# Conditioning weights summed along rows instead of down columns, projection fills moved to later slots, and one ScalarE operation for an input gate

### What is the reference?

```python
mod = jnp.einsum('bd,de->be', jax.nn.silu(c), w_ada[l]) + b_ada[l]       # 1024 -> 3072
shift, scale, gate = jnp.split(mod, 3, axis=-1)
h = rms_norm(x, norm_pre[l]) * (1.0 + scale[:, None, :]) + shift[:, None, :]
proj = jnp.einsum('bsd,de->bse', h, w_in[l])                             # 2048 x 1024 -> 3072
xa, ga, q, k, v, gb = jnp.split(proj, SPLIT_IDX, axis=-1)                # 512 columns each
xa = causal_depthwise_conv(xa, conv_w[l], conv_b[l])
ya = rg_lru(xa, ...) * jax.nn.silu(ga)      # r, i: sigmoids of block-diagonal 64x64 products; linear scan
ya = rms_norm(ya, norm_rec[l])
...                                          # rotary on q, k; attention with three dilations; yb
mix = jnp.einsum('bse,ed->bsd', jnp.concatenate([ya, yb], axis=-1), w_out[l])
x = x + gate[:, None, :] * rms_norm(mix, norm_post[l])
```

### Which lines change?

- The shift and scale parts of w_ada come transposed from the host, as 16 tiles of 128 output columns by 1024 inputs. TensorE spreads the row c over the partitions (`spread_c`), ScalarE takes its Silu, and VectorE multiplies each tile by it and sums along the row in one operation, which leaves one column of shift or scale per tile. The sum of the running accumulator over partitions on TensorE (`ada_columns`) goes.
- x is loaded ahead of the w_ada tiles; the angle work of the rotary moves ahead of the sums. For the first chunk ScalarE normalises x and evacuates all eight hT blocks, each as its column of shift and scale is there, and `in_proj_first` runs seven of the eight accumulation steps of xa and ga before it waits for the last block.
- w_lru of the later groups, w_q, x of the next chunk and w_v are loaded in that order behind w_ada.
- FILL: slots 0 to 3 hold 0, 3, 1 and 4 blocks (before 4 each), slots 4 to 15 hold 56 (before 48). The normalisation of the later chunks moves from slots 0, 2, 4 to 2, 4, 6, their transposes from 1, 3, 5 to 3, 5, 7, behind the first two fills and the rotary transposes of the slot.
- In the first five slots (PLAIN) the input gate's halves stay in their own partitions, and one operation of ScalarE takes both out of PSUM in place of two.
- The block-diagonal weights are stored 64 columns wide.

```diff
-
-
-FILL = [[("q", 2 * s), ("v", 2 * s), ("q", 2 * s + 1), ("v", 2 * s + 1)] for s in range(6)]
-FILL += [[("v", 12), ("q", 12), ("v", 13), ("v", 14)], [("v", 15), ("q", 13), ("q", 14), ("q", 15)]]
-FILL += [[("k", 0), ("k", 1), ("k", 2)]]
-FILL += [[("k", 3 + 3 * s), ("g", 2 * s), ("k", 4 + 3 * s), ("g", 2 * s + 1), ("k", 5 + 3 * s)] for s in range(4)]
-FILL += [[("k", 15), ("g", 8), ("g", 9)]]
-FILL += [[("g", 10 + 3 * s), ("g", 11 + 3 * s), ("g", 12 + 3 * s)] for s in range(2)]
+SM_CARRY, SM_ONE, SM_SSP, SM_STDP, SM_RSTDP, SM_POSF, SM_SP, SM_HB, SM_LNH, SM_B1, SM_RAW, SM_HI = 84, 88, 96, 112, 128, 144, 160, 164, 172, 173, 181, 197
+
+
+
+FILL = [[], [("q", 0), ("q", 1), ("q", 2)], [("q", 3)], [("v", 0), ("v", 1), ("v", 2), ("v", 3)]]
+FILL += [[("q", 4), ("v", 4), ("q", 5), ("v", 5)], [("q", 6), ("v", 6), ("q", 7), ("v", 7), ("q", 8)]]
+FILL += [[("v", 8), ("q", 9), ("v", 9), ("q", 10)], [("v", 10), ("q", 11), ("v", 11), ("v", 12), ("v", 13)]]
+FILL += [[("q", 12), ("v", 14), ("q", 13), ("v", 15), ("q", 14)], [("q", 15), ("k", 0), ("k", 1)]]
+FILL += [[("k", 2 + 3 * s), ("g", 2 * s), ("k", 3 + 3 * s), ("g", 1 + 2 * s), ("k", 4 + 3 * s)] for s in range(4)]
+FILL += [[("k", 14), ("k", 15), ("g", 8), ("g", 9), ("g", 10)], [("g", 11), ("g", 12), ("g", 13), ("g", 14), ("g", 15)]]
 NS = 16
+PLAIN = range(5)
 
 QK = [f for slot in FILL for f in slot if f[0] in "qk"]
 QKI = {f: i for i, f in enumerate(QK)}
-XN_SLOT = {0: 1, 2: 2, 4: 3}
-XT_SLOT = {1: 1, 3: 2, 5: 3}
+XN_SLOT = {2: 1, 4: 2, 6: 3}
...
 GN_SLOT = 12
 
-GATE_PART = {6: (0, 1), 7: (2,), 9: (3, 4), 10: (5, 6), 11: (7,)}
+GATE_PART = {7: (0,), 8: (1,), 9: (2, 3, 4), 10: (5, 6), 11: (7,)}
 NORM_SLOT = {9: 0, 13: 1, 15: 2}
 
...
 
-        o_wada = [o_QT, o_QT + 2048, o_V, o_V + 2048, o_LT, o_LT + 2048, o_LT + 4096, o_KT + 2048]
-        wada_sl = [f32v(o, 2048) for o in o_wada]
-        acc = f32v(o_R, 2048)
+        wadaT = [f32v(o + i * D, D) for o, n in ((o_LT, 6), (o_KT + 2048, 2), (o_QT, 4), (o_V, 4)) for i in range(n)]
+        SCR = f32v(o_R, D)
...
         def _(sp):
+            sp.dma_start(out=c_row, in_=crow_d).then_inc(sem("ld_crow"), 16)
+            sp.dma_start(out=posi, in_=pos_d).then_inc(sem("ld_pos"), 16)
             sp.dma_start(out=pp, in_=pp_d).then_inc(sem("ld_pp"), 16)
 
-            def ld_ada(kc):
-                sp.dma_start(out=wada_sl[kc], in_=wada_d[kc * 128:(kc + 1) * 128, 0:2 * D]).then_inc(sem("ld_wada%d" % kc), 16)
+            def ld_ada(n):
+                sp.dma_start(out=wadaT[n], in_=wadaT_d[n * 128:(n + 1) * 128, :]).then_inc(sem("ld_wada%d" % n), 16)
 
             def ld_x(blk):
-                if blk >= 4:
-                    sp.wait_ge(sem("v_xn"), blk - 3)
+                if 4 <= blk < 8:
+                    sp.wait_ge(sem("a_xn"), blk - 3)
+                elif blk >= 8:
+                    sp.wait_ge(sem("v_xn"), blk - 7)
                 sp.dma_start(out=xs[blk % 4], in_=x_d[blk * 128:(blk + 1) * 128, :]).then_inc(sem("ld_x%d" % (blk % 4)), 16)
 
-            ld_ada(0)
-            sp.dma_start(out=posi, in_=pos_d).then_inc(sem("ld_pos"), 16)
-            ld_x(0)
+            for t in range(4):
+                ld_x(t)
+            for n in range(16):
+                ld_ada(n)
+            sp.dma_start(out=wbd.rearrange("p g m -> p (g m)"), in_=wbd_d).then_inc(sem("ld_wbd"), 16)
             sp.dma_start(out=mask32, in_=mask_d).then_inc(sem("ld_mask"), 16)
-            for t in range(1, 4):
-                ld_ada(t)
-                ld_x(t)
-            for t in range(4, 8):
-                ld_ada(t)
-            sp.dma_start(out=wbd.rearrange("p g m -> p (g m)"), in_=wbd_d).then_inc(sem("ld_wbd"), 16)
+            sp.wait_ge(sem("ld_wq"), 16)
             for t in range(4, NB):
                 ld_x(t)
...
 
-            pool.wait_ge(sem("ld_wada4"), 16)
+            pool.wait_ge(sem("v_acc"), 3)
+            for cj in range(4):
+                pool.memset(XA[cj][:, 0:4], 0.0).then_inc(sem("p_xa0"), 1)
+            pool.wait_ge(sem("ld_wada9"), 16)
             load_x(0, 0)
             load_x(1, 0)
-            pool.wait_ge(sem("ld_wada6"), 16)
+            pool.wait_ge(sem("ld_wada15"), 16)
+            load_x(0, 1)
+            load_x(1, 1)
+            load_w("q")
+            load_x(0, 2)
+            load_x(1, 2)
+            pool.wait_ge(sem("ld_x2"), 32)
+            load_x(0, 3)
+            load_x(1, 3)
             load_w("v")
-            load_w("q")
-            for cj in range(1, 4):
-                load_x(0, cj)
-                load_x(1, cj)
...
-            def ada_columns():
-                pe.wait_ge(sem("v_acc"), 8)
+            def spread_c():
+                pe.wait_ge(sem("ld_crow"), 16)
                 pe.wait_ge(sem("p_const"), 3)
-                for i in range(16):
-                    ins = pe.matmul(bank(5, i, i + 1), lhsT=acc[:, i * 128:(i + 1) * 128], rhs=ones32[:, 0:1], start=True, stop=True)
-                ins.then_inc(sem("t_modc"), 1)
+                for h in range(2):
+                    ins = pe.matmul(bank(2 + h), lhsT=ones32[0:1, :], rhs=c_row[:, h * 512:(h + 1) * 512], start=True, stop=True)
+                ins.then_inc(sem("t_crow"), 1)
 
             def modulated(tc):
-                pe.wait_ge(sem("a_hT"), 4 * tc + 4)
-                pe.wait_ge(sem("v_hT"), 4 * tc + 4)
+                pe.wait_ge(sem("a_hT"), 4 * tc + 8)
+                if tc >= 1:
+                    pe.wait_ge(sem("v_hT"), 4 * tc)
 
             def in_proj(g, s):
...
                 for kc in range(8):
                     ins = pe.matmul(o, lhsT=WX[g][:, cj, kc, :], rhs=hT[:, kc, tc * 512:(tc + 1) * 512], start=(kc == 0), stop=(kc == 7))
                 ins.then_inc(sem("t_ga" if g else "t_xa"), 1)
+
+            def in_proj_first():
+                o = [turn(PROJI[0, g]) for g in range(2)]
+                for kcs in (range(7), (7,)):
+                    for g in range(2):
+                        pe.wait_ge(sem("ld_p%s0" % "xg"[g]), 16)
+                        for kc in kcs:
+                            pe.wait_ge(sem("a_hT"), kc + 1)
+                            ins = pe.matmul(o[g], lhsT=WX[g][:, 0, kc, :], rhs=hT[:, kc, 0:512], start=(kc == 0), stop=(kc == 7))
+                        if kc == 7:
+                            ins.then_inc(sem("t_ga" if g else "t_xa"), 1)
 
             def fill(s, p):
                 kind, i = FILL[s][p]
...
                 for g in range(2):
                     for a in range(2):
-                        k0, m0 = 64 * a, 64 * (a ^ g)
-                        ins = pe.matmul(bank(gate_bank(s, g), 0, 512, m0, m0 + 64), lhsT=wbd[k0:k0 + 64, g * 4 + cj, m0:m0 + 64], rhs=XC[s % 2][k0:k0 + 64, :],
+                        k0, m0 = 64 * a, 64 * (a ^ (g and s not in PLAIN))
+                        ins = pe.matmul(bank(gate_bank(s, g), 0, 512, m0, m0 + 64), lhsT=wbd[k0:k0 + 64, g * 4 + cj, :], rhs=XC[s % 2][k0:k0 + 64, :],
                                         start=True, stop=True)
...
             for p in range(4):
                 x_transpose(0, p)
-            ada_columns()
-            pe.wait_ge(sem("ld_wbd"), 16)
             for s in range(NS):
+                if s == 1:
+                    pe.wait_ge(sem("ld_wbd"), 16)
                 if s >= 1:
                     gates(s - 1)
                 if s < NS:
-                    in_proj(0, s)
-                    in_proj(1, s)
-                    for p in range(2):
-                        if s in XT_SLOT:
-                            x_transpose(XT_SLOT[s], 2 * p)
-                            x_transpose(XT_SLOT[s], 2 * p + 1)
+                    if s == 0:
+                        in_proj_first()
+                    else:
+                        in_proj(0, s)
+                        in_proj(1, s)
+                    for p in range(min(2, len(FILL[s]))):
                         fill(s, p)
                 if s == NS - 1:
                     gates(s)
...
                         gate_sum(h)
                 if s < NS:
-                    for p in range(2, len(FILL[s])):
-                        fill(s, p)
+                    for p in range(2, max(4, len(FILL[s]))):
+                        if s in XT_SLOT and p < 4:
+                            x_transpose(XT_SLOT[s], 2 * p - 4)
+                            x_transpose(XT_SLOT[s], 2 * p - 3)
+                        if p < len(FILL[s]):
+                            fill(s, p)
                     if s >= 6 and (s - 6) % 4 == 0:
                         lru_ss((s - 6) // 4, 0)
...
             act.wait_ge(sem("p_const"), 2)
             act.activation(out=smc(SM_SC, 8), in_=ppc(PP_C, 8), func=AF.Silu).then_inc(sem("a_sc"), 1)
-            act.activation(out=smc(SM_SP, 4), in_=ppc(PP_LAM, 4), func=AF.Exp, scale=-1.0).then_inc(sem("a_sp"), 1)
-            act.wait_ge(sem("a_sp"), 1)
-            act.activation(out=smc(SM_SP, 4), in_=smc(SM_SP, 4), func=AF.Ln, bias=1.0).then_inc(sem("a_sp"), 1)
```

(143 more changed lines are left out.)

27 lines of the change are left out of this document (10 added, 17 removed).

### What does the profiler show before the change?

One profiled execution on the slowest core, in us unless ns is written; L12 is line 12 of the kernel. 1 busy time (PEld: TensorE's weight loads), 2 busy tenths in 40 slices (PEclk: granted clock), 3 DMA queues, 4 the chain that ended last, 5 costly groups with the idle time before them and its releaser, 6 DMA issues.

```text
span 502.9 us, 10453 instructions; the slowest of 8 cores (499.2 to 502.9 us)
## 1 busy us (share of the span) xinstructions
PE 387.4 (77%) x3596; PEld 198.7 (40%) x3596; DVE 370.9 (74%) x513; ACT 354.6 (71%) x558; POOL 59.0 (12%) x76
## 2 busy tenths in 40 slices
PE   0024689959858995989979768778978888997994
PEld 0024334424323442334434323445555665543441
DVE  1586748486686878898889855689688897577776
ACT  3110578977978987586877797987778998755552
POOL 1022000000000010000000000024244544500000
PEclk9999999969979999799999999766789999998999
DMA  8999955050020256022180004400460000466796
GB/s 231 335 324 210 210 100 153 0 167 2 1 83 2 72 104 119 1 84 52 34 206 5 2 0 177 160 2 3 75 96 3 3 5 1 128 207 209 284 299 214
DMA packets 15779, 54.86 MB, mean 109 GB/s; under 512 B 1648, under 2 KB 3824, under 8 KB 14064
## 3 DMA queue, kind: packets, MB, share of 16 engines
q1 hardware_dynamic: 12960, 45.81, 29.1%
q0 software_dynamic: 2768, 8.39, 10.1%
HBM read 52.10 MB, written 10.49 MB: 124 GB/s over the span
## 4 chain that ended last, share of the span: by engine, by line
PE 32%; ACT 21%; DVE 19%; issue 13%; DMA 11%; SPq 1%; POOL 1%; DVEq 1%; ACTq 0%; POOLq 0%
DMA big<-x 11%; PE ps L700 9%; PE ps L536 6%; PE ps L517 4%; ACT big L900 4%; PE ps L657 3%; DVE big L1203 3%; PE ps L531 3%; DVE big L1109 3%; PE ps L628 2%; ACT L784 2%; DVE big L1139 2%; ACT big L720 2%; ACT big L784 1%; DVE big L1141 1%
## 5 line engine op out<-in xcount | busy, mean ns | idle before, releaser
L536 PE MATMUL ps<-big 128*128 128x512 bf16 x384 | 92.6, 392 | 8.8 <-DVE big L1141 8.8
L900 ACT ACTIVATE big<-ps 128x1024 bf16<-128x1024 f32 x76 | 75.0, 1028 | 10.1 <-PE ps L628 9.9
L1203 DVE TENSOR_TENSOR big<-big 128x1024 bf16<-128x1024 bf16 x76 | 63.2, 867 | 16.6 <-ACT big L900 16.4
L517 PE MATMUL ps<-big 128*128 128x512 bf16 x256 | 64.7, 408 | 8.1 <-ACT big L734 4.3
L657 PE MATMUL ps<-big 128*64 128x128 bf16 (+2 forms) x1136 | 59.1, 245 | 12.2 <-DVE big L1203 9.8
L700 PE MATMUL ps<-big 128*128 128x512 bf16 x256 | 57.6, 387 | 3.5 <-DVE big L1260 3.5
L536 PEld LDWEIGHTS ps<-big 128*128 128x128 bf16 x384 | 37.5, 100 | 55.2 <-issue 17.4
L628 PE MATMUL ps<-big 64*128 64x32 bf16 (+1 forms) x984 | 45.5, 225 | 7.8 <-ACT big L900 5.9
L517 PEld LDWEIGHTS ps<-big 128*128 128x128 bf16 x256 | 25.0, 103 | 52.6 <-issue 30.1
L628 PEld LDWEIGHTS ps<-big 64*128 64x128 bf16 x984 | 33.0, 137 | 30.7 <-issue 30.7
L493 PE MATMUL ps<-big 128*128 128x128 bf16 x128 | 11.9, 269 | 39.8 <-DVE big L1005 38.0
(11 more groups left out here) (120 smaller groups left out, 636.8 us busy)
## 6 DMA issues: line engine op xcount, KB each, us to landing
big<-x SPq DMA_DIRECT2D x32, 512.0 KB, 6.0
big<-w_ada SPq DMA_DIRECT2D x8, 1024.0 KB, 18.9
out<-big SPq DMA_DIRECT2D x15, 512.0 KB, 3.1
big<-w_att POOLq DMA_DIRECT2D x4, 1024.0 KB, 14.2
big<-w_ada SPq DMA_DIRECT2D x8, 512.0 KB, 4.7
big<-vscr SPq DMA_DIRECT2D x2, 2048.0 KB, 9.8
big<-w_lru POOLq DMA_DIRECT2D x8, 256.0 KB, 29.2
vscr<-big SPq DMA_DIRECT2D x1, 2048.0 KB, 13.4
```

The lines of the kernel that those rows point to most:

```text
L517: ins = pe.matmul(o, lhsT=WX[g][:, cj, kc, :], rhs=hT[:, kc, tc * 512:(tc + 1) * 512], start=(kc == 0), stop=(kc == 7))
L536: ins = pe.matmul(o, lhsT=hT[:, kc, i * 128:(i + 1) * 128], rhs=W_[:, kc, :], start=(kc == 0), stop=(kc == 7))
L900: act.activation(out=Pt[pt], in_=view(ps[:, sb_ * 512:sb_ * 512 + 1], [[512, 2], [1, 512]]), func=AF.Exp, scale=0.125).then_inc(sem("a_e"), 1)
L1203: dve.tensor_tensor(out=pv, in0=pv, in1=mview, op=ALU.mult).then_inc(sem("v_p"), 1)
```

### What were the times without the change?

| | before |
|---|---|
| three timed runs | 506.42, 512.9, 522.14 us; median 512.9 us |
| profiled execution, its own time | 504.4 us |
| its span on the slowest core | 502.9 us (cores 499.2 to 502.9 us) |
| busy over the span | TensorE 387.4 us (77%), VectorE 370.9 (74%), ScalarE 354.6 (71%), GpSimd 59.0 (12%) |
| chain that ended last | TensorE 32%, ScalarE 21%, VectorE 19%, issue 13%, DMA 11% |
| w_ada loads, shift and scale | 8 of 1,024 KB |

### What was predicted before the run?

The head was taken as bound by the last w_ada tile and its sums, the slots by keeping TensorE fed. 14 + 4 + 1 - 4 = 15 us off some 510 gave 495 us, range 485 to 507.

### Faster or slower?

Slower: a run takes 1.1% more time than it did.

The changed kernel takes 511.4 us (median of 20 runs, 509.35 to 514.82), the kernel before 505.7 us (median of 20; the table of the profile before has three of them). The ratio is 1.0107 with a 95% interval of 1.0086 to 1.0128: slower by about 1%, or 5.4 us by the ratio. Four of the 20 runs before, those of 512.9 and 522.1 us among them, were in a slower state of the chip, and every ratio here goes by the other, fast runs. The profiled execution of the changed kernel took 513.07 us, its slowest core 511.5 us, the others from 503.4 us; before, the cores lay between 499.2 and 502.9 us.

A forecast was written before the change was run, and what follows sets the result against it.

The forecast's parts named there:

- The head becomes 14 us shorter: Head: sixteen half-width sums fit behind the loads, last tile lands near 40 us, xa evacuated near 45.5 us, before 59.62.
- That takes 14 us off the path: Head to slots: the slots inherit the head's 14 us if TensorE is kept fed.
- Slots 4 to 15 lengthen by about what slots 0 to 3 lose: Slots: the 64 fills are the same, eight more of them in slots 4 to 15, so lengthening and shortening about cancel.
- The transposes placed later remove a wait, 4 us: Slots: transposes waited 2.67 us, the next fill 2.71 us in slot 3; placed later, perhaps 4 us in all go.
- One gate operation fewer, 1 us of gain: First five slots: halving the 1.39 us gate operations gives 3.5 us on ScalarE, partly on the path; 1 us counted.
- Late weights cost 4 us: Slots 1 to 3 and 8: weights that land late and k's load were set against the gain at 4 us.
- The strongest way to the other side: Slots 4 to 15: eight moved fills at 3.57 us are 28 us against 14, near 524 us; slower by over 2%: 0.05.

The follow-up runs named there:

- the early run: New head with the old slots, w_v and w_q asked for behind the fourteenth of sixteen w_ada tiles instead of the last: 506.6 us, ratio 0.9993 to the kernel before.

### Why was the prediction wrong?

The prediction was 495 us, 15 us off a base of some 510; the kernel became 5.4 us slower by the ratio (511.4 against 505.7 us, ratio 1.0107, interval 1.0086 to 1.0128). The base itself was some 4 us high.

**The main cause.** The new arrangement of the sixteen slots (stages of one 512-row chunk and one 128-channel group each), in which fills (blocks of the q, k, v and gb projections) and the normalisation of x move to later slots, costs some 17 us: with the head of before and the new slots the kernel took 523.0 us (ratio 1.0325, interval 1.0288 to 1.0362). The new head gives back some 11 us of that, and only there: with the slots of before it gave nothing (ratio 1.0017 and, with the fills' weights asked for as early as before, 0.9993). A full first slot waits for the weights of its fills, so at the orders of loads that were run the lead of 11.4 us to the first convolution is kept only where the first slots are thin; therefore eight fills and one normalisation moved to later slots, and those slots grew by more than the first ones lost.

Step by step, as the prediction put it:

- *The head becomes 14 us shorter.* The mechanism was right and the size nearly so: xa, the first projection, is evacuated at 48.1 us instead of 59.6; 45.5 was expected. The last w_ada tile landed later than the 40 us that was reckoned, so that its sum started at 43.06 us. And xa's last step stood behind seven steps of ga in TensorE's order: ten matmuls ran from 43.94 us on, 4.43 us in all, where two had been reckoned.
- *That takes 14 us off the path.* This step failed. The next limit stood right behind the first. With the new head and the old slots the kernel took 506.8 us (ratio 1.0017, interval 0.9999 to 1.0036): TensorE waited 10.6 and 3.2 us for the weights of the fills, and slot 0 took 32.7 us in place of 17.1. With these weights asked for as early as before, the kernel took 506.6 us (ratio 0.9993, interval 0.998 to 1.0006): TensorE still waited 11.8 us for them, and the DMA engines were full from 20 to 60 us, at a share of 1.00 or more. In the kernel before, these weights had landed by 59.9 us and TensorE came to the fills at 61.7 us without a wait, so an estimate from these two times is that a shorter head could have won only some 2 us at that order of loads, of the 7 us that the sum over partitions took.
- *Slots 4 to 15 lengthen by about what slots 0 to 3 lose.* This step failed, and by most. Slots 0 to 4 lost eight fills and became 11.4 us shorter (88.7 to 77.3 us). Slots 5 to 15 became 30.4 us longer (165.3 to 195.7 us): 15.3 in slots 5 to 7, where a normalisation, the transposes of two chunks and two more fills stand now, 1.4 in slot 8, 4.1 in slot 9 and 10.4 in slots 13 to 15, less 0.8 in slot 10. In slots 13 to 15, with two fills more each and TensorE busy 29.8 of 34 us from 273 us on, that is 1.7 us for each of six fills; a fill of eight matmuls takes 1.89 us in the timeline of this kernel.
- *The transposes placed later remove a wait, 4 us.* This step had the wrong sign. With the old order inside the slot, and all else of the change, the kernel took 507.9 us (ratio 1.0015, interval 0.999 to 1.004), by the ratios 4.6 us less. The wait of 2.71 us ahead of the fill in the kernel before was for VectorE's rotary operation, which frees a PSUM bank, and not for the transposes, which ran inside it. Behind the fills, which now waited 5.54 us for a bank, they ran later, and so did their evacuations on ScalarE, which stand ahead of the decay and the square root that the scan waits for: in slot 5 the square root ended 13.3 us after the slot's convolution, with the old order 8.1. The new order won 1.7 us in slot 3 and lost 5.2 and 4.0 us in slots 5 and 7.
- *One gate operation fewer, 1 us of gain.* It takes 0.69 us in place of 1.39. With two operations again the kernel took 513.3 us (ratio 1.0147, interval 1.0121 to 1.0173), so the gain is between nothing and some 4 us.
- *Late weights cost 4 us.* The waits themselves stayed under that. On the changed kernel's slowest core TensorE has no wait for weights in slots 1 to 3 and one of 2.2 us for k's weights in slot 9; on the other cores the waits are up to 2.1 us in slot 1 and up to 2.7 us for k. The larger price was paid in the fills that stand later so that they need not wait.
- *Not in the prediction:* three gate parts (multiply-and-adds of the gate columns of w_ada) stand in slot 9 after the change, with two buffers for their tiles. VectorE waited 3.49 us for the third tile. With two parts there the kernel took 509.1 us (ratio 1.0055, interval 1.0035 to 1.0075), 2.6 us less.

The strongest way to the other side that the prediction named, fills moved back into full slots, is what happened. Its 28 us came near the 30.4 us by which slots 5 to 15 grew, but by luck: it took for each of eight fills the 3.57 us of one that stood behind a wait, and at the 1.7 to 1.9 us of most fills eight are some 14 us. The rest is in the main the order and the normalisation in slots 5 to 7 and the third gate part in slot 9.

The Trainium skill, "TensorE: Matmul & The Clock Gate", in its specification table, gives ScalarE and VectorE a strict first-in, first-out queue. The trace agrees: the square root stood behind the transposes' evacuations on ScalarE, and it moved by 5.2 us with them.

The Trainium skill, "DMA: Bandwidth & Descriptors", section "Queues, rings and completion order", says that each DMA engine takes turns between the queues that have work for it. The runs fit this: with the weights asked for earlier on GpSimd's queue, the last conditioning tile, on SyncE's queue, landed at 45.1 us in place of 43.2 (medians of the cores), and the first convolution behind it came 2.2 us later (49.3 against 47.1 us).

What stays open: with the old order slots 5 to 7 still take 52.3 us, before 45.4; these 6.9 us were not split between the normalisation that moved there and the two fills. The old order and the two gate parts were not run together. Nor was another order of loads run with the new head and the old slots: the first fill needs q's weights, which were asked for behind v's in the early run, and x of the next chunk and small loads shared the DMA engines with them. So it is shown that the head gave nothing with these two orders of loads, and not that it can give nothing.

### What carries over to other kernels?

Before a shorter head is booked as a gain, ask what the next stage needs and when that lands: here the DMA engines were full up to that time, and a chain of computation that was shorter by some 10 us moved the wait and not the end (ratios 0.9993 and 1.0017). Fills that are moved should be priced by the slot that receives them, which may be full, and not by the slot that they leave, which may have been waiting for something else. And an operation's place in the program order of an engine is set against what stands behind it in that order: where evacuations stand ahead of the link that a recurrence waits for, what delays them delays the recurrence, by 5.2 us in slot 5 here.

### What did the runs show of the hardware?

A product with its sum along the row cost VectorE no more than a multiply-and-add: 1.23 us for 128x1024 f32, with a read of the accumulator of 0.08 us that begins before it ends, where the multiply-and-add of the gate parts takes 1.28 us in the same shape. In the profiled executions the cores of the changed kernel spread over 8.1 us (503.4 to 511.5), before over 3.7 us; part of it is in slots 7 and 9, which took 19.2 to 21.8 and 22.6 to 24.5 us by core, and the time is that of the slowest.
